# Low parts of nine weight units computed by VectorE in place of GpSimd, in a two-block transformer kernel

### Which function is being tuned?

```python
def rms_norm(x, g):
    xf = x.astype(jnp.float32)
    y = xf * lax.rsqrt(jnp.mean(xf * xf, axis=-1, keepdims=True) + NORM_EPS)
    return (y * g.astype(jnp.float32)).astype(x.dtype)
...
def first_block(...):
    h = rms_norm(x, mix_norm_g[l])
    proj = h @ w_in[l]
    q, kv, gate_logits, conv_in = jnp.split(proj, splits, axis=-1)
    ...
    attn = nsa_attention(q, kv, gates, rel_bias, cmp_pos[l], cmp_w1[l], cmp_w2[l])
    conv = conformer_conv(conv_in, conv_w[l], conv_b[l], conv_ln_g[l], conv_ln_b[l])
    x = x + jnp.concatenate([attn, conv], axis=-1) @ w_out[l]
    h = rms_norm(x, ffn_norm_g[l])
    x = x + conv_glu_ffn(h, w_up[l], ffn_conv_w[l], ffn_conv_b[l], w_down[l])
    return rms_norm(x, final_norm_g)
```

### What was edited?

GpSimd no longer makes the low parts of unit 0 of conv and of units 8 to 15 of q; VectorE makes them, at the places that the diff shows. One step of ScalarE's and two of TensorE's first attention steps move by one unit or two, and `take_q(2)`, `take_q(3)` and `weighted(3)` of VectorE change places with their neighbours.

```diff
@@ -766,18 +766,19 @@
             conv_hi(0)
             hi("q", 0, 11)
             conv_hi(1)
-            hi("q", 0, 12)
+            his("q", 0, 12, 14)
             exps(0)
-            hi("q", 0, 13)
+            hi("q", 0, 14)
             exps(1)
-            his("q", 0, 14, 16)
+            hi("q", 0, 15)
+            hi("w_out_conv", 0, 0)
             turned(0)
-            hi("w_out_conv", 0, 0)
+            hi("w_out_conv", 0, 1)
             exps(2)
-            hi("w_out_conv", 0, 1)
+            turned(1)
+            hi("w_out_conv", 0, 2)
             exps(3)
-            turned(1)
-            his("w_out_conv", 0, 2, 4)
+            hi("w_out_conv", 0, 3)
             for n in range(NQ // 2):
                 if n > 1:
                     turned(2 * n)
@@ -993,7 +994,7 @@
 
 
             for ph in ("conv", "kv", "gates", "q"):
-                for j in (0, *range(3, UPS[ph])) if ph == "conv" else range(UPS[ph]):
+                for j in range(3 if ph == "conv" else 0, UPS[ph] // 2 if ph == "q" else UPS[ph]):
                     if ph == "conv" and j == 7:
                         pool.wait_ge(sem("bias_row"), 1)
                         pool.dma_start(bias_d, bias_row[0:NQ, :]).then_inc(sem("bias_stored"), 16)
@@ -1192,8 +1193,11 @@
             tiny_refine(ROOT[0], x_var, x_root, x_r).then_inc(sem("x_root"), 1)
             at.wait_for(sem("x_root"), 1)
             at.wait_for(sem("gain"), 1)
-            for b, c in ((0, 0), (0, 1), (0, 2), (1, 2)):
-                rooted(b, c)
+            rooted(0, 0)
+            rooted(0, 1)
+            lows("conv", 0, 0, 1)
+            rooted(0, 2)
+            rooted(1, 2)
             turned(1, 3)
             normed(0, 2)
             rooted(0, 3)
@@ -1355,29 +1359,36 @@
             for t in range(CT):
                 v.scalar_tensor_tensor(conv_y[:, t, :], conv_y[:, t, :], vcol("conv_ln_g", t), nv_conv[:, 2, :], ALU.mult, ALU.mult)\
                     .then_inc(sem("conv_scaled"), 1)
+            lo("q", 0, 8)
             for t in range(CT):
                 dve.wait_ge(sem("conv_sigmoid"), t + 1)
                 v.scalar_tensor_tensor(conv_y[:, t, :], conv_y[:, t, :], vcol("conv_ln_b", t), conv_sq[:, t, :], ALU.add, ALU.mult)\
                     .then_inc(sem("conv_gated"), 1)
+            lo("q", 0, 9)
             take_q(1)
+            lo("q", 0, 10)
             for half in range(2):
                 t = 4 * half
                 dve.wait_ge(sem("conv_hi"), half + 1)
                 v.tensor_tensor(yp[:, CT + t:CT + t + 4, T:], conv_y[:, t:t + 4, :], yp[:, CT + t:CT + t + 4, 0:T].bitcast(f32), ALU.subtract)\
                     .then_inc(sem("mixed"), 1)
+            lo("q", 0, 11)
             scores(0)
             scores(1)
+            lo("q", 0, 12)
             weighted(0)
+            lo("q", 0, 13)
+            take_q(2)
             weighted(1)
-            take_q(2)
+            lows("q", 0, 14, 16)
             lows("w_out_conv", 0, 0, 1)
             scores(2)
             scores(3)
             lows("w_out_conv", 0, 1, 2)
             weighted(2)
+            take_q(3)
+            lows("w_out_conv", 0, 2, 3)
             weighted(3)
-            lows("w_out_conv", 0, 2, 3)
-            take_q(3)
             lows("w_out_conv", 0, 3, 4)
 
             def y_lo(n):
@@ -2069,10 +2080,12 @@
                 free("q", 0, 2 * g - 2 if g else -1)
                 for u in range(4):
                     unit("q", 0, 4 * g + u, 4 * u, 4, GC, ((g + 1) % 2 * 2, (g + 1) % 2 * 2 + 1), hp, KT - 1)
-                    if (g, u) == (0, 1):
+                    if (g, u) == (0, 2):
                         pe.wait_ge(sem("conv_done"), 1)
                         sums(banks[:, 7, 0:T], conv_y, CT).then_inc(sem("conv_sum"), 1)
                     if (g, u) == (3, 0):
+                        turns(0)
+                    if (g, u) == (3, 1):
                         free("q", 0, 6)
                         scores(1)
                     if (g, u) == (3, 2):
@@ -2093,8 +2106,6 @@
                     pe.wait_ge(sem("gates_tok"), 1)
                     pe.wait_ge(sem("variance"), ROOT["conv"])
                     scores(0)
-                if g == 2:
-                    turns(0)
 
             def values(n):
```

### What did one profiled run look like?

How to read it: one execution, slowest core, us unless ns; L and a number is a source line. 1 busy time by engine, 2 the same in 40 slices (tenths; PEclk the granted TensorE clock), 3 DMA queues, 4 the chain that set the end, 5 groups by cost and what they waited for, 6 DMA issues and landing times.

```text
span 2864.3 us, 46483 instructions
## 1 busy us (share of the span) xinstructions
PE 2823.7 (99%) x15657; PEld 2418.5 (84%) x15657; DVE 1983.8 (69%) x3056; ACT 1381.2 (48%) x1832; POOL 209.3 (7%) x102
## 2 busy tenths in 40 slices
PE   8998999999999999999999999999999999999998
PEld 7887988888888888888888888888888888888886
DVE  6987778866886787677875777777655555555554
ACT  5335756644554455545443555554454434443443
POOL 6773010000000002000000000000000000000000
PEclk9999999999999999999999999999999999999999
DMA  8864366555665565555555555555566556656654
GB/s 242 208 159 122 90 163 195 184 191 183 183 190 184 183 184 167 171 144 158 144 176 184 173 175 168 177 168 188 189 197 195 188 190 194 190 186 195 193 189 142
DMA packets 529206, 508.57 MB, mean 178 GB/s; under 512 B 89915, under 2 KB 451275, under 8 KB 528587
## 3 DMA queue, kind: packets, MB, share of 16 engines
q1 hardware_dynamic: 528459, 505.05, 58.5%
q0 software_dynamic: 560, 2.12, 0.2%
q10 hardware_dynamic: 80, 0.01, 0.0%
HBM read 504.93 MB, written 2.12 MB: 177 GB/s over the span
## 4 chain that ended last, share of the span: by engine, by line
PE 94%; DVE 5%; ACT 1%; DMA 0%; issue 0%; SPq 0%; ACTq 0%; DVEq 0%
PE banks L1839 36%; PE banks L1840 18%; PE banks L1867 9%; PE banks L1869 9%; PE banks L1868 9%; PE banks L1852 3%; PE banks L1814 1%; PE banks L1854 1%; DVE w_two L1035 1%; PE banks L1822 1%; PE banks L2113 1%; PE banks L1823 1%; PE banks L1824 1%; DVE arena L1051 0%; PE banks L2212 0%; PE banks L2261 0%
## 5 line engine op out<-in xcount | busy, mean ns | idle before, releaser
L600 ACT ACTIVATE w_two<-w_raw 128x1024 fp32r<-128x1024 f32 (+1 forms) x952 | 999.1, 1054 | 1179.4 <-PE banks L1840 637.5
L1035 DVE TENSOR_TENSOR w_two<-w_raw,w_two 128x1024 fp32r<-128x1024 f32 (+2 forms) x880 | 1073.6, 1228 | 660.3 <-ACT w_two L600 653.9
L1839 PE MATMUL banks<-hp,w_two 128*128 128x512 f32 x3200 | 1137.3, 400 | 2.3 <-DVE hp L1177 1.0
L1840 PE MATMUL banks<-hp,w_two 128*128 128x256 f32 x3200 | 895.3, 280 | 0.0
L1839 PEld LDWEIGHTS banks<-hp,w_two 128*128 128x128 f32 x3200 | 602.8, 188 | 149.8 <-issue 4.8
L1840 PEld LDWEIGHTS banks<-hp,w_two 128*128 128x128 f32 x3200 | 605.0, 189 | 1.5 <-issue 1.0
L1839 PE MATMUL banks<-yp,w_two 128*128 128x512 f32 x1344 | 475.0, 399 | 2.6 <-DVE yp L1472 2.5
L1840 PE MATMUL banks<-yp,w_two 128*128 128x256 f32 x1344 | 376.9, 280 | 0.0
L1839 PEld LDWEIGHTS banks<-yp,w_two 128*128 128x128 f32 x1344 | 252.5, 188 | 66.0 <-DVE yp L1472 3.6
L1867 PE MATMUL banks<-w_two,yp 128*128 128x512 f32 x704 | 274.6, 390 | 0.0
L1869 PE MATMUL banks<-w_two,yp 128*128 128x512 f32 x704 | 274.0, 389 | 0.0
(11 more groups left out here) (302 smaller groups left out, 2527.8 us busy)
## 6 DMA issues: line engine op xcount, KB each, us to landing
w_raw<-in_w_in SPq DMA_DIRECT2D x480, 256.0 KB, 3.1
w_raw<-in_w_up SPq DMA_DIRECT2D x352, 256.0 KB, 2.9
w_raw<-in_w_ffn_gate SPq DMA_DIRECT2D x176, 256.0 KB, 2.8
w_raw<-in_w_ffn_up SPq DMA_DIRECT2D x176, 256.0 KB, 2.9
w_raw<-in_w_ffn_down SPq DMA_DIRECT2D x176, 256.0 KB, 3.3
w_raw<-in_w_down SPq DMA_DIRECT2D x160, 256.0 KB, 2.9
w_raw<-in_w_out SPq DMA_DIRECT2D x128, 256.0 KB, 3.6
w_raw<-in_w_mla_proj SPq DMA_DIRECT2D x64, 256.0 KB, 3.0
```

The lines of the kernel that those rows point to most:

```text
L600: nc.scalar.activation(w_hi[:, s, 0:n], w_raw[:, s, 0:n], ACT.Copy).then_inc(hi_ready, 1)
L1035: v.tensor_tensor(w_lo[:, s, 0:n], w_raw[:, s, 0:n], w_hi[:, s, 0:n].bitcast(f32), ALU.subtract)\
L1839: mm(banks[:, b, :], w_hi[:, s, at:at + P], rhs[:, kt, :], start=kt == kt_first, stop=False)
L1840: ins = mm(banks[:, b, 0:T], w_lo[:, s, at:at + P], rhs[:, kt, 0:T], start=False, stop=kt == kt_last)
```

### How fast was the old version?

| | before |
|---|---|
| median of 3 runs | 2866.34 us (2866.09 to 2872.87) |
| profiled execution | 2866.41 us, span 2864.3 us, granted clock 0.996 |
| TensorE busy | 2823.7 us, 99% |
| VectorE / ScalarE / GpSimd busy | 1983.8 / 1381.2 / 209.3 us |
| low part of a unit on VectorE (L1035), mean | 1228 ns x880 |
| low part of a unit on GpSimd (L1006), mean | 2473 ns x72 |
| share of the chain that ended last | PE 94%, DVE 5%, ACT 1% |

### Did it help?

Change in run time: -0.37%.

| | before | after |
|---|---|---|
| median of the first comparison, 5 runs each | 2866.28 us (2857.12 to 2872.87) | 2853.91 us (2850.41 to 2856.11) |
| ratio, 95% interval | | 0.9963 [0.9947, 0.9979] |
| second comparison, 19 and 10 runs | 2863.93 us | 2853.19 us |
| ratio, 95% interval | | 0.9976 [0.9964, 0.9989] |
| span of the profiled execution | 2864.3 us | 2851.0 us |

The kernel is faster. The medians lie 12.4 us apart in the first comparison and 10.7 in the second. The first ratio means 10.6 us (6.0 to 15.2), the second, over more runs, 6.9 us (3.2 to 10.3).

A forecast was written before the change was run, and what follows sets the result against it. It took TensorE as the limit except for holes waiting for VectorE, and VectorE as the chain at the start. Savings of 6.9 us in q and 0.8 us at the start gave 2858.5 us, 8 in 10 between 2855.8 and 2862.0.

The forecast's parts named there:

- The q stage, forecast 6.9 us: Q stage: TensorE's three waits for VectorE, 8.4 us in all, shrink once GpSimd is out of the stretch; about 6.9 us saved.
- the first weighting: Q stage, VectorE: with GpSimd out of the way it ends near 247 us in place of 250.6.
- the 2.8 us for the first weighted probabilities: Q stage: TensorE's 2.8 us wait for VectorE closes, as the weighting ends earlier and the transposes stand one unit later.
- the 3.1 us for the chunks of group 2: Q stage: TensorE's 3.1 us wait for VectorE to take these chunks closes.
- 1.2 of the 2.5 us for group 3: Q stage: about 1.2 of TensorE's 2.5 us wait stays, since group 3 must be taken before the next projection starts.
- The 0.3 us that it allowed for a late third weighting: Q stage: the third weighting comes late and may cost 0.3 us.
- The way to the other side that the prediction named: Q stage: VectorE's low parts reach TensorE too late; one miss per group of four costs 3 to 5 us net, 2870 us.
- The start, forecast 0.8 us: Start of the kernel: VectorE is the chain itself; 2.0 us go, one low part of 1.2 us comes, 0.8 us saved.
- the sum for VectorE's chain: Start: four scalings take 1.75 us alone instead of 3.79 beside GpSimd, plus one low part of 1.2 us; 0.8 us saved.
- Nothing later is tied to absolute time, so all of it should reach the end: Rest of the kernel: the savings of the q stage and the start, 6.9 and 0.8 us, arrive whole in the kernel's time.
- the one of 0.38: Whole kernel: chance 0.38 that it gets faster by over 0.3%.
- the one of 0.59: Whole kernel: chance 0.59 that its time stays within 0.3% of the kernel before.

### Why was the prediction right in kind and too small?

**Main cause.** VectorE was late because GpSimd worked beside it, and TensorE stood waiting for VectorE. With GpSimd out of the second half of the q stage and of the first unit, TensorE's waits from 200 to 300 us fell from 9.3 to 2.9 us. At the start TensorE began its hundredth matmul at 25.9 and 26.1 us in two profiles, and at 27.8 and 28.0 us in two of the kernel before. That is 6.4 and 1.9 us, 8.3 us in all; 2.0 of the 6.4 us come with the new order of the steps alone. Giving GpSimd eight subtractions that nobody reads, beside the otherwise unchanged new kernel, took the whole gain away: 2863.6 us against 2862.9 us for the kernel before, ratio 0.9999, waits of 11.2 us in the q stage.

**How the two engines collide.** In the kernel before, GpSimd's low part ran from 22.71 to 25.10 us; VectorE's, begun at 22.86, ended at 26.19, which is 1.09 us after GpSimd's end and so nearly its own time (1.2 us) after GpSimd was through. In a run in which VectorE began 0.37 us ahead of GpSimd it took 1.21 us. The Trainium skill, page "SBUF — State Buffer", section "Who interferes with whom", states that a VectorE instruction with two inputs in SBUF contends with a GpSimd instruction that reads SBUF, and that "Issue order, not op shape, decides who blocks." By that, the trace agrees in both orders.

**The q stage, forecast 6.9 us, measured 6.4.** The prediction held that the first weighting would end near 247 us and not at 250.6, and it ended at 247.0. It held that the 2.8 us for the first weighted probabilities and the 3.1 us for the chunks of group 2 would close, and that 1.2 of the 2.5 us for group 3 would stay. Both closed; 1.6 us stayed of the third. The 0.3 us that it allowed for a late third weighting did not show. One step was left out: the sum over the convolution's channels now stands one unit of q later, so centring and squares come later too; TensorE waits 1.3 us for the squares, where before it had waited 0.7 us ahead of the plain sum and not at all for the squares. The way to the other side that the prediction named, low parts that come too late for TensorE, did not occur: TensorE had no wait for a low part from 200 to 300 us. It did occur with GpSimd kept busy beside, with 6.9 us in two waits. The order of the steps and the engine both matter: with the moves alone the waits are 7.3 us and the kernel takes 2858.9 us against 2862.9 (ratio 0.9987 [0.9974, 0.9999]); taking GpSimd out removes the other 4.4 us.

**The start, forecast 0.8 us, measured 1.9.** The step that failed is the sum for VectorE's chain: it priced the four scalings (3.79 to 1.76 us) and the added low part (1.2 us), and took the rest of the chain as it was. VectorE's chain got 3.1 us shorter (15.8 to 12.7 us), because the low part of conv unit 2, which had been stuck behind GpSimd for 2.1 us, now runs ahead of it. It was in the trace of the kernel before, as an operation of 3.33 us where its kind takes 1.2. Only 1.9 of the 3.1 us reached TensorE, which had waited 1.0 us for that part of the chain and 0.9 us for the scaled x. That the low part was stuck hangs on 0.2 us of timing: two runs with the old order at the start escaped it. In one of them, whose input came when it does in the kernel before, the hundredth matmul began at 27.0 us. So about 0.9 us of the start's gain is that escape, which the old order can have too, and about 1 us is what the prediction had priced at 0.8. The waits of the start alone would mislead here: in four profiles some 1 to 1.6 us of them lie under a stretch at 1.2 GHz between 14 and 19 us, in which TensorE is slower instead of idle. With unit 0 of conv alone on VectorE the kernel took 2857.4 us against 2862.9 (ratio 0.9990 [0.9977, 1.0003]).

**The absolute time, forecast 2858.5, measured 2853.9 us.** The larger failed step is "Nothing later is tied to absolute time, so all of it should reach the end": the sum puts nothing for the rest of the kernel and takes TensorE's pace there as the same before and after. The saved waits did reach the end, but more came. The profiled spans differ by 13.3 us, the waits by 9.0; of these 9.0 us, 0.7 is a wait near 400 us that was 1.5 us in one profile of the kernel before and 0.8 in the other. TensorE has two paces at full clock, 346.7 and 353.3 ns from one pair of matmuls to the next. It changes between them at some of its waits, and also, without a wait, where other matmuls come between two pairs (in the first profile of the kernel before, from 353.3 to 346.7 ns between 1592 and 1597 us). In the first pair of profiles the kernel before was at the slow pace and the changed one at the fast pace from 610 to 858 us, where the two spans drew apart by another 4.7 us with no wait between. The same changed kernel, profiled again, was at the slow pace there. An account of all eight profiles closes with it. Waits are TensorE's from its first transposes on; "pace" is the share of pairs at the slow pace times 4752 pairs times 6.67 ns; "clock" is half the time inside the span in which the granted clock was 1.2 GHz and not 2.4. The last four rows are the new kernel with unit 0 back on GpSimd, the old one with only unit 0 moved, the old one with only the steps moved, and the new one with the eight idle subtractions:

| profile | span | waits | pace | clock | rest |
|---|---|---|---|---|---|
| before | 2864.3 | 24.2 | 20.8 | 6.8 | 2812.5 |
| before, again | 2868.4 | 23.8 | 22.3 | 10.2 | 2812.1 |
| after | 2851.0 | 15.2 | 16.1 | 6.8 | 2812.9 |
| after, again | 2850.8 | 13.9 | 20.1 | 5.1 | 2811.7 |
| q part alone | 2858.7 | 15.6 | 21.6 | 10.2 | 2811.3 |
| unit 0 of conv alone | 2854.9 | 19.5 | 10.2 | 11.9 | 2813.3 |
| moves alone | 2858.4 | 19.7 | 13.5 | 13.6 | 2811.6 |
| after, GpSimd busy | 2859.8 | 24.3 | 13.0 | 10.2 | 2812.3 |

The rest is the same within 2.0 us, while the spans differ by 17.6. Waits are what the change sets: 24 us before, 14 to 15 after. Pace and clock add 22 to 33 us; they differ by 5 us between the two profiles of the kernel before and by 2 us between the two of the changed one. Single runs of the kernel before lie between 2854 and 2873 us. So 8.3 us of the gain can be laid to the change, 6.4 in the q stage and 1.9 at the start, which is 0.6 more than the sum of the forecast (6.9 and 0.8). The two ratios, 10.6 us (6.0 to 15.2) and 6.9 us (3.2 to 10.3), agree with that. In the first pair of profiles 4.7 us of pace came on top, and these carried the time out of the range. That the pace fell this way in the first comparison was luck, as far as the runs show: two profiles of each kernel cannot tell whether the change makes the fast pace more likely. Of the prediction's chances, the first ratio (0.37% faster) fell in the one of 0.38, faster by over 0.3%, and the repeated one (0.24%) in the one of 0.59, within 0.3%. A range of 6 us around the forecast was too narrow for a kernel whose three runs already spread over 7.

What stays open: what makes TensorE take one pace or the other after a wait. That it can differ in one kernel from 600 to 850 us is shown, its cause is not. Whether the low parts on VectorE without the moves would do as well was not tried.

### What carries over to other kernels?

Before pricing a move between VectorE and GpSimd, look for VectorE operations that take longer than others of their own shape while GpSimd works: here each of the three that we followed was a collision, and went when GpSimd was out of the way. Price the waits of TensorE one by one, and mind that a GpSimd operation that nobody waits for can still hold VectorE off, and TensorE with it. When a change is worth 0.3%, count the waits in two profiles of each kernel, and look at when TensorE reaches the same matmul in both: single runs of this kernel differ by up to 0.7%.

### What did the runs show of the hardware?

- Where they collide, VectorE and GpSimd take turns by whole operations: 3.33 us for a low part begun 0.15 us behind GpSimd's, 1.21 us for one begun 0.37 us ahead; a subtraction on 128x6 takes 2.26 us beside GpSimd and 0.17 alone. VectorE's reductions out of PSUM took 1.27 to 1.30 us per two in either case.
- One VectorE operation on 128x2 took 18.29 us in the changed kernel, while GpSimd worked through seven low parts and a DMA issue without a pause; it takes 0.17 us in the kernel before and took 2.32 us in the second profile of the changed one. TensorE's waits in this profile show nothing of it. With unit 0 of conv alone on VectorE the same operation took 18.37 us, and TensorE then waited 0.5 us at 55.4 us for the reduction behind it:

```profile
34.95 18.29 DVE L1269 TENSOR_SCALAR vec<-vec 128x2 f32<-128x2 f32 x1
```

```profile
35.48 7.10 POOL L1007 TENSOR_TENSOR w_two<-w_raw,w_two 128x1024 fp32r<-128x1024 f32 x3
42.53 1.21 POOL L1003 DMA_DIRECT2D yp_f<-bias_by_distance  x1
43.76 9.44 POOL L1007 TENSOR_TENSOR w_two<-w_raw,w_two 128x1024 fp32r<-128x1024 f32 x4
```

- TensorE, full clock, no waits, the same pairs of matmuls (512 and 256 columns): 346.7 or 353.3 ns from pair to pair, kept for up to hundreds of microseconds. It changed at waits as short as 0.27 us, and in places without a wait where other matmuls came between. Some stretches had the same pace in all eight profiles (fast from 420 to 580 us, slow from 1470 to 1575 us), others did not.
- The granted clock was 1.2 GHz for 13.6 and 20.4 us of the span in two profiles of the kernel before, and for 13.6 and 10.2 us in two of the changed one.
